# Gathered expert rows placed by halves, in either order of u and v

**Profile.** How to read it: one execution, slowest core, us unless ns; L and a number is a source line. 1 busy time by engine, 2 the same in 40 slices (tenths; PEclk the granted TensorE clock), 3 DMA queues, 4 the chain that set the end, 5 groups by cost and what they waited for, 6 DMA issues and landing times.

```text
span 2608.6 us, 29977 instructions
## 1 busy us (share of the span) xinstructions
PE 1781.6 (68%) x10772; PEld 1219.8 (47%) x10772; DVE 1458.6 (56%) x4013; ACT 686.6 (26%) x1584; POOL 718.6 (28%) x649
## 2 busy tenths in 40 slices
PE   8999769989799788996777777785323333233333
PEld 8889647766477575774554555553000000000000
DVE  1551154477643225546767645556756777577764
ACT  2551122466432112335653311111100110001000
POOL 0000112222222002222223322334434444344441
PEclk9989879999899899998988888897556666666665
DMA  8537879975689668996657999999999999999996
GB/s 283 200 114 252 309 273 395 362 293 210 267 339 395 273 239 317 406 363 263 236 218 296 405 369 420 421 421 421 421 364 421 421 421 420 373 420 421 421 420 252
DMA packets 134851, 882.75 MB, mean 338 GB/s; under 512 B 16688, under 2 KB 23216, under 8 KB 32304
## 3 DMA queue, kind: packets, MB, share of 16 engines
q0 software_dynamic: 92880, 673.75, 64.4%
q1 hardware_dynamic: 24448, 171.37, 17.4%
q10 hardware_dynamic: 17376, 35.72, 4.0%
HBM read 860.80 MB, written 19.98 MB: 338 GB/s over the span
## 4 chain that ended last, share of the span: by engine, by line
PE 46%; DMA 36%; issue 7%; DVE 5%; POOL 3%; ACT 2%; ACTq 1%; SPq 0%; DVEq 0%; POOLq 0%
PE psum L641 20%; DMA uv<-in_exp_uv,idx 16%; DMA kT<-in_exp_uv,idx 10%; PE psum L937 8%; PE psum L917 8%; DMA v<-in_exp_uv,idx 5%; PE psum L655 3%; DMA w<-in_exp_uv,idx 2%; POOL uv L615 2%; DMA xs<-hx 1%; PE psum L777 1%; PE psum L795 1%; DVE uv L1586 1%; POOL v L615 1%; PE psum L692 1%
## 5 line engine op out<-in xcount | busy, mean ns | idle before, releaser
L615 POOL DMA_INDIRECT uv<-in_exp_uv,idx x474 | 522.2, 1102 | 1609.4 <-PE psum L917 1073.3
L1586 DVE CUSTOM_DVE_ANT_0 uv<-uv,xs 128x1024 f32<-128x1024 f32 x474 | 575.6, 1222 | 452.4 <-DMA uv<-in_exp_uv,idx 402.9
L917 PE MATMUL psum<-uv,wst 128*32 128x512 f32 x1896 | 444.7, 801 | 375.8 <-DVE wst L1563 344.7
L641 PE MATMUL psum<-xn,w 128*128 128x256 f32 (+1 forms) x3072 | 587.7, 351 | 7.9 <-DVE xn L1297 5.1
L641 PEld LDWEIGHTS psum<-xn,w 128*128 128x128 f32 x3072 | 512.8, 195 | 89.7 <-issue 33.7
L917 PEld LDWEIGHTS psum<-uv,wst 128*32 128x32 f32 x1896 | 78.2, 132 | 570.4 <-DVE wst L1563 405.5
L1235 ACT ACTIVATE small<-small 128x4 f32<-128x4 f32 x160 | 32.9, 205 | 981.8 <-DVE small L1586 981.0
L917 PE MATMUL psum<-v,wst 128*32 128x512 f32 x220 | 127.1, 947 | 76.2 <-DVE wst L1563 76.2
L917 PE MATMUL psum<-kT,wst 128*32 128x512 f32 x224 | 118.2, 939 | 70.5 <-DVE wst L1563 53.2
L917 PE MATMUL psum<-w,wst 128*32 128x512 f32 x220 | 103.0, 1040 | 79.7 <-DVE wst L1563 79.7
L960 ACT ACT_TABLE_LOAD x114 | 146.3, 1283 | 3.9 <-issue 1.8
(11 more groups left out here) (178 smaller groups left out, 2414.5 us busy)
## 6 DMA issues: line engine op xcount, KB each, us to landing
w<-in_wts SPq DMA_DIRECT2D x144, 1024.0 KB, 8.8
xs<-hx ACTq DMA_DIRECT2D x80, 128.0 KB, 13.7
w<-in_caches SPq DMA_DIRECT2D x8, 1024.0 KB, 4.9
uv<-in_exp_uv,idx POOLq DMA_INDIRECT x474, 19.0
srch<-scs ACTq DMA_DIRECT2D x40, 128.0 KB
scs<-work ACTq DMA_DIRECT2D x16, 256.0 KB, 7.5
u<-in_keys SPq DMA_DIRECT2D x3, 1024.0 KB, 5.8
hx<-y ACTq DMA_DIRECT2D x5, 512.0 KB, 6.8
```

The source lines that it names most:

```text
L615: nc.gpsimd.indirect_dma_start(out=uv[SLOT[m]], out_offset=None, in_=exp_uv, in_offset=bass.IndirectOffsetOnAxis(ap=idx[k % IDX_RING][:, 4 ...
L641: last = nc.tensor.matmul(bank(n)[:, part * T:(part + 1) * T], wslot[position(n) % W_RING][:, k, part * P:(part + 1) * P], rows_of[:, k, : ...
L917: last = nc.tensor.matmul(psum[32 * j:32 * j + 32, s, :], wst[k % 2][:, j, :], uv[SLOT[item_of(4 * k + j)]][:, D + s * 512:D + (s + 1) * 512],
L1586: nc.vector.tensor_tensor_reduce(row, row, xs[:, j, :], 1.0, 0.0, ALU.mult, ALU.add, a_dot[k % 2][:, j:j + 1]).then_inc(dots, 1)
```

**Starting point.**

| | us |
|---|---|
| median of 3 runs | 2612.31 (2609.85 to 2618.79) |
| the profiled execution | 2611.04 |
| its span | 2608.6 |

**Computes.**

```python
def peer(xn, w_pq, sub_keys, expert_u, expert_v):
    ...
        ts, ti = lax.top_k(s, PEER_TOPK)
        ...
        idx = jnp.take_along_axis(cand_i, best_j, axis=-1)
        g = jax.nn.softmax(best_s, axis=-1)
        u = expert_u[idx]
        act = jax.nn.gelu(jnp.einsum('thkd,td->thk', u, xt).astype(jnp.float32))
        w = (g * act).astype(xt.dtype)
        return jnp.einsum('thk,thkd->td', w, expert_v[idx])
```

**Modification.** A slot is cut into halves of 1024 floats. A gather needs two adjacent free halves of one buffer, and takes u from the left and v from the right, or the other way round, in which case it reads a second table in device memory that has v ahead of u. The u half counts as free after its own dot, the v half after the values of its group of four, as before. `half_plan` chooses place and order for each gather while the program is written. `Weave` is told of 7 halves for u and 11 for v in place of 9 slots. The buffers and their sizes are the same (18 halves, then 8 and 6 more), and so are the bytes of each gather.

```diff
     def __init__(self, gather, search):
         self.gather, self.search = gather, search
         self.now, self.bus, self.asks = 0.0, 0.0, 0.0
-        self.i, self.slots, self.extra = 0, FIRST_SLOTS, 0.0
+        self.i, self.u_slots, self.v_slots, self.extra = 0, U_SLOTS, V_SLOTS, 0.0
         self.asked, self.route, self.piece, self.piece_at = 0, 0, 1, 0.0
         self.scored_at, self.asked_at, self.idx_at = [], [], []
         self.landed, self.done_at, self.freed = [], [], []
 ...
     def issue(self):
         n = len(self.landed)
-        while n < min(GATHERS, TOPK * self.route) and n - self.slots < len(self.freed):
+        while (n < min(GATHERS, TOPK * self.route) and n - self.v_slots < len(self.freed)
+               and n - self.u_slots < len(self.done_at)):
             self.asks = max(self.asks + ASK_US, self.idx_at[n // TOPK])
-            if n >= self.slots:
-                self.asks = max(self.asks, self.freed[n - self.slots])
+            if n >= self.v_slots:
+                self.asks = max(self.asks, self.freed[n - self.v_slots])
+            if n >= self.u_slots:
+                self.asks = max(self.asks, self.done_at[n - self.u_slots])
             self.bus = max(self.bus, self.asks + LANDING_US) + US_PER_MB
             self.landed.append(self.bus)
             n += 1
 ...
             elif s == 2 * DT:
                 do("conv_end", g)
         if g == LATE:
-            weave.slots += 4
+            weave.u_slots += 4
+            weave.v_slots += 4
         if mark:
             mark(("attended", g), weave.i)
         weave.extra = 0.0
 ...
 ITEMS = GATHERS + TILES
-FIRST_SLOTS = 9
-
-
-def slot_plan():
+U_SLOTS, V_SLOTS = 7, 11
+UV_HALVES, VALUES_HALVES, KEYS_HALVES, RING_HALVES = 18, 4, 4, 2 * W_RING
+def half_plan():
     marks = {}
     skip = lambda *_: None
     walk(skip, skip, skip, mark=lambda name, i: marks.__setitem__(name, i))
-    grown = [(item_of(marks["attended", LATE] + 12), 4), (item_of(marks["routed", LATE] + 12), 3)]
-    last = {s: None for s in range(FIRST_SLOTS)}
-    released = lambda m: m if m % (PER_TILE + 1) != H_AT else m + 16
-    slots, before = [], []
+    opened = [0] * UV_HALVES + [item_of(marks["attended", LATE] + 12)] * (VALUES_HALVES + KEYS_HALVES)
+    opened += [item_of(marks["routed", LATE] + 12)] * RING_HALVES
+    ends = [0, UV_HALVES, UV_HALVES + VALUES_HALVES, UV_HALVES + VALUES_HALVES + KEYS_HALVES, len(opened)]
+    region = [sum(p >= e for e in ends) for p in range(len(opened))]
+    q_before = lambda q: q - (q > H_AT)
+    free_at, held = [0.0] * len(opened), [None] * len(opened)
+    place, turned, before = [], [], []
     for m in range(ITEMS):
-        while grown and m >= grown[0][0]:
-            for _ in range(grown.pop(0)[1]):
-                last[len(last)] = None
-        new = [s for s in last if last[s] is None]
-        s = new[0] if new else min(last, key=lambda k: released(last[k]))
-        slots.append(s)
-        before.append(last[s])
-        last[s] = m
-    return slots, before, len(last)
-
-
-SLOT, BEFORE, SLOTS = slot_plan()
-
-
-def landed_in_slot(m):
-    return 16 * sum(SLOT[k] == SLOT[m] for k in range(m + 1))
-
-
-def encoder(nc, ctx, x, xT, wts, keys_d, cols_d, rows_d, consts_d, caches, hist, exp_uv,
+        live = [p for p in range(len(opened)) if m >= opened[p]]
+        tile, q = divmod(m, PER_TILE + 1)
+        if q == H_AT:
+            p = min(live, key=lambda p: free_at[p])
+            place.append(p)
+            turned.append(False)
+            before.append([held[p]])
+            held[p], free_at[p] = ("h", m), m + 16.0
+            continue
+        ends_at = {"u": m + 1.0, "v": m - q_before(q) % 4 + 9.5}
+        choices = []
+        for p in live:
+            if p + 1 in live and region[p] == region[p + 1]:
+                for v_first in (False, True):
+                    kinds = "vu" if v_first else "uv"
+                    edges = 0.0
+                    for side, kind in ((p - 1, kinds[0]), (p + 2, kinds[1])):
+                        if side in live and region[side] == region[p]:
+                            edges += min(abs(free_at[side] - ends_at[kind]), 8.0)
+                    late = max(free_at[p], free_at[p + 1])
+                    choices.append((late + (edges + abs(free_at[p] - free_at[p + 1])) / 20, p, v_first))
+        _, p, v_first = min(choices)
+        place.append(p)
+        turned.append(v_first)
+        before.append([held[p], held[p + 1]])
+        for side, kind in zip((p, p + 1), "vu" if v_first else "uv"):
+            held[side], free_at[side] = (kind, m), ends_at[kind]
+    return place, turned, before, len(opened)
+PLACE, TURNED, BEFORE, PLACES = half_plan()
+def landed_in_place(m):
+    return 16 * sum(PLACE[k] == PLACE[m] for k in range(m + 1))
+def encoder(nc, ctx, x, xT, wts, keys_d, cols_d, rows_d, consts_d, caches, hist, exp_uv, exp_vu,
             y_p, y_s, k_p, v_p, c_p, k_s, v_s, c_s):
     def sb(name, n):
 ...
     u_s = us_r.rearrange("p (c s t) -> p c s t", c=DT, s=STREAMS)
     wslot = [w_r[:, s * 2048:(s + 1) * 2048].rearrange("p (c n) -> p c n", c=DT) for s in range(W_RING)]
     keys = u_r[:, 0:2048].rearrange("p (h k) -> p h k", h=PH)
-    uv = [r[:, s * 2048:(s + 1) * 2048] for r, n in ((uv_r, FIRST_SLOTS), (v_r, 2), (kT_r, 2), (w_r, W_RING)) for s in range(n)]
+    home = [(r, p * D) for r, n in ((uv_r, UV_HALVES), (v_r, VALUES_HALVES), (kT_r, KEYS_HALVES), (w_r, RING_HALVES)) for p in range(n)]
+    def at_place(p, n):
+        r, o = home[p]
+        return r[:, o:o + n]
+    def u_half(m):
+        return at_place(PLACE[m] + (1 if TURNED[m] else 0), D)
+    def v_half(m):
+        return at_place(PLACE[m] + (0 if TURNED[m] else 1), D)
     ck = [w_r[:, s * 2048:s * 2048 + 1024].rearrange("p (h t) -> p h t", h=HEADS) for s in range(W_RING)]
     cv = [w_r[:, s * 2048 + 1024:(s + 1) * 2048].rearrange("p (h e) -> p h e", h=HEADS) for s in range(W_RING)]
     xs = xs4[:, :].rearrange("p (j n) -> p j n", j=4)
 ...
     def _(pool):
         def free(m):
-            b = BEFORE[m]
-            if b is not None:
-                tile, q = divmod(b, PER_TILE + 1)
-                if q == H_AT:
-                    pool.wait_ge(y_stored, 16 * (tile + 1))
-                else:
-                    pool.wait_ge(v_used, (PER_TILE * tile + q - (q > H_AT)) // 4 + 1)
-            elif SLOT[m] >= FIRST_SLOTS + 4:
-                pool.wait_ge(blk_ps, GROUPS * BLOCKS)
-            elif SLOT[m] >= FIRST_SLOTS + 2:
-                pool.wait_ge(p_ps, 64)
-                pool.wait_ge(k_stored, 32)
-            elif SLOT[m] >= FIRST_SLOTS:
-                pool.wait_ge(p_out, 32)
-                pool.wait_ge(v_stored, 48)
+            for side, b in enumerate(BEFORE[m]):
+                p = PLACE[m] + side
+                if b is not None:
+                    kind, was = b
+                    tile, q = divmod(was, PER_TILE + 1)
+                    i = PER_TILE * tile + q - (q > H_AT)
+                    if kind == "h":
+                        pool.wait_ge(y_stored, 16 * (tile + 1))
+                    elif kind == "u":
+                        pool.wait_ge(dots, i + 1)
+                    else:
+                        pool.wait_ge(v_used, i // 4 + 1)
+                elif p >= UV_HALVES + VALUES_HALVES + KEYS_HALVES:
+                    pool.wait_ge(blk_ps, GROUPS * BLOCKS)
+                elif p >= UV_HALVES + VALUES_HALVES:
+                    pool.wait_ge(p_ps, 64)
+                    pool.wait_ge(k_stored, 32)
+                elif p >= UV_HALVES:
+                    pool.wait_ge(p_out, 32)
+                    pool.wait_ge(v_stored, 48)
         for i in range(GATHERS):
             tile, q = divmod(i, PER_TILE)
 ...
                 m = h_item(tile)
                 free(m)
                 pool.wait_ge(hx_stored[tile], 32)
-                pool.dma_start(uv[SLOT[m]][:, 0:D], hx[tile * P:(tile + 1) * P, 0:D]).then_inc(uv_landed[SLOT[m]], 16)
+                pool.dma_start(at_place(PLACE[m], D), hx[tile * P:(tile + 1) * P, 0:D]).then_inc(uv_landed[PLACE[m]], 16)
             k = PH * tile + h
             m = item_of(i)
             if c == 0:
                 pool.wait_ge(idx_ready, k + 1)
             free(m)
-            nc.gpsimd.indirect_dma_start(out=uv[SLOT[m]], out_offset=None, in_=exp_uv,
+            nc.gpsimd.indirect_dma_start(out=at_place(PLACE[m], 2 * D), out_offset=None, in_=exp_vu if TURNED[m] else exp_uv,
                                          in_offset=bass.IndirectOffsetOnAxis(ap=idx[k % IDX_RING][:, 4 * j + kq:4 * j + kq + 1], axis=0)
-                                         ).then_inc(uv_landed[SLOT[m]], 16)
+                                         ).then_inc(uv_landed[PLACE[m]], 16)
         pool.wait_ge(k_stored, 32)
         pool.wait_ge(v_stored, 48)
         pool.wait_ge(c_stored, 32)
 ...
                 pe.wait_ge(y_done, k // 32)
             for s in range(2):
                 for j in range(4):
```

(20 more changed lines are left out.)

**Predicted.** It took full DMA engines to bound the kernel from about 1500 us, and slots to limit the last group's attention before. Twelve earlier gathers at 1.5 us net give 18 us of 2612: 2594 us expected, between 2562 and 2626.

**Effect.** Run time went up by 2.4%.

| | us |
|---|---|
| median after | 2674.08 (2670.63 to 2681.01, 4 runs) |
| median before, beside it | 2611.23 (2609.85 to 2618.79, 4 runs) |
| ratio | 1.0238, 95% interval 1.0209 to 1.0267 |
| the profiled execution after | 2681.01, span 2678.8 |

What follows compares the result with a forecast made beforehand.

Steps and rivals of the forecast that it cites:

- the tail is bound by the bus: From about 1500 us the DMA engines are full at 420 to 422 GB/s, so each gather costs 2.5 us there.
- GpSimd stood for a free slot in the attention stage: Between 1150 and 1400 us GpSimd stood 161.9 of 250 us behind value matmuls for a free slot, in 12 waits.
- the rows run 6 to 7 ahead, a fifth more, and 12 more gathers go out before the tail: Halves let gathers run 6 to 7 ahead of the dot; some 8 more at 1200 to 1400 us, 4 more before the tail.
- each gather done earlier is a gain of 1.5 us: Each of 12 gathers takes 2.5 us from the tail, but its dot lengthens the vector front: 1.5 us net, 18 us in all.
- the first tile's 128 gathers run dry: In the earlier attention stage little is won, with no GpSimd work from 900 to 950 us anyway.
- The way named for the other side: In the front, non-adjacent free halves make the vector engine wait for 8 landings: about 20 us later, near 2632 us; slower 0.20.

**Why the prediction was wrong.**

The kernel became 2.4% slower, 2674 us for 2611, where 18 us less had been forecast. The main cause is one number in the plan that places the halves. It takes a v half to be held until 9.5 gathers after the first of its group. With 5.5 there, and nothing else changed, the kernel took 2601.9 us in place of 2674: 72 us less, and 0.27% less than the kernel before, 2610.3 us beside it (interval 0.10% to 0.44%).

How it works. The plan takes, but for a small term for the neighbours, the pair of halves that it believes free first. It counts a u half as free 1 after its gather, and a v half on average 8 after (9.5 less the mean place of 1.5 in the group of four), 7 later. The walk that sets the order of the dots counts on 11 and 7, that is 4 later. So the plan passes by v halves that are long free and puts gathers on u halves handed back just now: in the last attention GpSimd stood 209 us for dots and 5.5 us for the value matmuls, with 5.5 in the plan 91 and 78 us. Call lead the number of gathers between a gather and the dot that it must wait for. Of the gathers 180 to 338 in the last group's front 53 of 159 had a lead of at most 4; whole slots in the same order have 6 of 158, the plan with 5.5 has 2 of 159. Dots came every 3.2 us and a gather's median from issue to landing was 9.5 to 9.7 us in that attention, so a lead of three is used up and one of four nearly so. The same 110 dots took 351 us at a DMA share of 0.92 in the changed kernel, 325 us at 0.98 with whole slots, 313 us at 1.00 with 5.5.

The granted clock of TensorE does not explain the loss. The changed kernel took 2670.6 to 2681.0 us at a mean granted clock of 0.801 to 0.811 of full speed, while executions of the kernel before took 2603.4 and 2610.9 us at 0.808 and 0.806.

The steps of the prediction:

- That the tail is bound by the bus (the DMA engines are full), at 2.5 us a gather: held. The changed kernel's windows there show 420 to 422 GB/s too. The Trainium skill's page "DMA: Bandwidth & Descriptors", section "Bandwidth", gives 425 GB/s as measured on one core for a transfer of 16 MB from device memory into SBUF, the on-chip buffer memory. The stream of 1.05 MB gathers here comes within about 1% of it.
- That GpSimd stood for a free slot in the attention stage: held as a reading. It said nothing of how much the order could change. The old order has the dots at fixed places, and there the halves brought no gain at all: with the halves and the old order the kernel took 2608.8 us beside 2609.1. That kernel still had 9.5 in the plan, and 34 of the gathers 131 to 383 had a lead of at most 4 (69 in the changed kernel), so in these runs short leads cost time only together with the dense order.
- That the rows run 6 to 7 ahead, a fifth more, and 12 more gathers go out before the tail: failed, and twice. This is the step that the outcome hangs on. The lead is that of the numbers that the walk is told, not that of the plan, which gave a third of the gathers 180 to 338 (53 of 159) a lead of 4 or less. Over the last attention the mean lead was 5.8 in the changed kernel and 6.3 both with 5.5 and with whole slots, though a whole slot waits for the value matmuls as well. And the walk, which is computed anew, moved far more than a fifth: the last attention got 110 dots for 40, and 384 dots for 297 stood ahead of its h rows.
- That each gather done earlier is a gain of 1.5 us: failed. With 5.5 in the plan the same 87 dots (384 for 297) stand ahead of the tail and the kernel is 8 us faster than the one before, 0.1 us for each. In its profiled execution the tail is some 163 us shorter and all that lies ahead of it some 150 us longer. The prediction saw that the first tile's 128 gathers run dry, and took it for a stretch with little to win. It grew: the stretch from the second group's attention to the next norm had a DMA share of 0.51 after the change and 0.81 before, and a second one came at 1911 to 1992 us (0.57), as the next 256 were used up too. But the kernel with 5.5 has the same two stretches (0.53 and 0.56), so they do not by themselves make the loss. That they take back most of the gain is likely, and not shown. With whole slots this order took 2627.3 us beside 2609.1: 0.73% slower (0.44% to 1.01%).
- The way named for the other side, adjacent halves not free in time and dots that wait in the front, at 2632 us: the waits did come, 51 us for landings in the last attention. But that pairs must be adjacent is not the reason, as the plan with 5.5 keeps that rule and is the fastest of all. And its size was too small by 42 us: it counted 8 gathers, where 32 of those used in the last attention alone had a lead of at most 4.

The loss is shared between the fronts: with the halves placed as in the changed kernel and the dense order in the last group's front alone the kernel took 2642.3 us, in the second group's alone 2638.4, beside 2609.1. The second table is no part of it: reading only the table with u first gave 2669.1 us.

What stays open: how the 18 us of the dense order with whole slots divide between the two stretches without gathers and the slower attention, as no run separates them; and what 5.5 in the plan would bring in the old order, which was not run.

The Trainium skill's page "Perfetto Trace Analysis", section "Optimization Strategy", says that the same gap repeating on the engine that should be saturated can mean that there is not enough SBUF for the next tile. Here the gaps of the DMA engines in the attention stage fit that reading only half: with the very same 18 halves the share went from 0.92 to 1.00 when other halves were chosen.

**What to carry to other kernels.**

When buffers are handed out by a plan, look at what each transfer must wait for, and count how many wait for work that lies less than the time of one landing back; the number of buffers does not tell it, and one constant that is too cautious can cost more than the finer buffers bring. Where two models share a quantity (here how long a half is held, in the plan and in the walk), they must agree on it. And where an order is computed from a buffer count, read the new order before the price is put on the buffers: work that runs ahead of a fixed set leaves a hole later, and may bring little even where nothing else is lost: 8 us here, for 87 gathers moved.

**What was not expected of the hardware.**

About half of the gathers (306 of 640) from a second table of 134 MB change nothing that can be measured: 2669.1 us with one table, 2674.1 us with two, where the ratio of each to the kernel before is known within 0.3% either way, and the full stretches run at 420 to 422 GB/s with both. GpSimd's wait for a dot costs little in itself: the issue followed 0.3 and 0.8 us after the end of the dot it had waited for.
